# Three stages led by a residual: the sum of squares moves from TensorE to GpSimd, inputs are mixed four tiles ahead, v is turned later

## The chip, the cores and the metric

The kernel runs on one core of a Trainium2 chip. The time is that of one execution on the device in microseconds (us); lower is better. The kernel before takes 2156.86 us, the median of three runs (2155.21 to 2158.61).

## The reference

One sequence of 512 tokens, 1024 channels, float32. Two blocks follow one another; the second is the one that the change touches:

```python
def second_block(x, norm_gains, ...):
    for i in range(2):
        h = _rmsnorm(x, norm_gains[i, 0])
        h = _rwkv7_time_mix(h, ...) if i == 0 else _sgu_mixer(h, ...)
        x = x + _rmsnorm(h, norm_gains[i, 1])
        h = _rmsnorm(x, norm_gains[i, 2])
        h = (silu(h @ w_gate[i]) * (h @ w_up[i])) @ w_down[i]
        x = x + _rmsnorm(h, norm_gains[i, 3])
    return x

def _rmsnorm(x, g):
    return x * rsqrt(mean(x * x, axis=-1) + 1e-6) * g

def _sgu_mixer(x, w_in, b_in, ln_w, ln_b, ws, bs, w_out):
    u, v = split(gelu(x @ w_in + b_in), 2)
    v = layer_norm(v, ln_w, ln_b)
    s = per block of 128 tokens and group of 128 channels: ws_masked[g] @ v + bs[g]
    return (u * s) @ w_out
```

In the time mix, six inputs are mixed out of each token and the one before it, `x + (shift(x) - x) * mix`; three of them go through products of 1024 x 1024 for r, k and v.

## The kernel before

Activations stand with channels on partitions: a tile is 128 channels x 512 tokens, and 1024 channels are eight tiles (KD). A product `h @ w` is cut into units: one unit gives 128 output channels from all eight input tiles, into one PSUM bank. For precision, weights and activations are each split into a high and a low half; a tile of a unit is three matmuls (lines 247 to 249: high x high, low activation x high weight, high activation x low weight). SyncE loads a unit's weights four units ahead; ScalarE takes the high half (`split_hi`, line 226), VectorE the low half (`split_lo`, line 232), both in two slots, so unit n+2 is split once unit n is done. Nothing reorders the work: each engine has its own queue, written out by hand, and takes it strictly in that order; semaphores join the queues.

Three stages begin with a residual: the two GLUs of the second block (`ffn1`, `ffn2`, class `FFN` with `conv` false) and the gate (`pe_gate`, `act_gate`, `dve_gate`). Each of them begins with a *lead* (class `Lead`): for each tile k of x, VectorE scales the previous stage's output (`scale`, line 1235), adds it into x (`add`, line 1240), and takes the low half of x times gain (`dve_lo`, line 415); ScalarE takes the high half (line 411) and then the square (line 435). The norm's factor 1/rms is not needed for the products themselves; it multiplies their results. So TensorE starts on units 0 and 1 as tiles come (`two_units`, line 258: unit 1 lags unit 0 by LAG = 3 tiles), and after each step it also adds the square of one tile over partitions by a product with a matrix of ones (`pe_sum_of`, line 441; each such product shows as a pair of matmuls). When eight are done, VectorE makes the mean (line 446), ScalarE the root, VectorE the reciprocal (line 351), and it waits through all of that in its queue. In a GLU its next operations are the scaled unit 0 (line 1497) and the low half of unit 3's weights. In the gate it scales unit 0 (line 2987), ScalarE takes its Gelu (line 2933) and after it the high half of unit 3's weights, and VectorE the low half.

The gate's units 0 to 7 give v, units 8 to 15 give u. Each tile of v is turned to tokens on partitions: four transposes on TensorE (`turn_v`, line 2866), a copy by ScalarE (`turned`, line 2926) and a row sum by VectorE (`summed`, line 2991). Units 2 to 8 each have such a turn after their first four tiles; it waits for the Gelu of the tile and for the copy of the turn before, with the rest of the unit behind it in TensorE's queue. After the last turn come the mean and variance of v, and the first spatial products (line 2876) behind unit 10.

In the time mix, r, k and v (p = 0, 1, 2) have eight units each. While the last unit of p runs, VectorE mixes the inputs of p+1 (`mix`, line 1658; low half line 1666, which is issued behind the mix of the next tile), ScalarE takes the high halves (line 1709). N_AHEAD = 5 tiles go ahead of the split of unit 1's weights and of the copy that frees the bank of unit 1 (line 1728); the rest follows. TensorE runs units 0 and 1 of p+1 by `two_units`, and waits for the bank at step LAG.

Class `Norm` (line 274) is the other way to sum squares, in use elsewhere in the kernel: GpSimd adds the squares of tiles 0 to 6 (`pool_sum`, line 320), and two products of ones sum that and the square of tile 7 (`pe_sums`, line 328).

Of the kernel before, what the change touches and what calls it, by code (L numbers as in the profile page):

```python
# [29 lines left out]
KD = D // P  # L30
# [88 lines left out]
def build(nc, A, out):  # L119
# [137 lines left out]

    def two_units(pe, ats, kts, dsts, rhs_hi, rhs_lo, k_ready, norm=None):

        for step in range(kts + LAG):  # L260
            for at, dst, k in zip(ats, dsts, (step, step - LAG)):
                if 0 <= k < kts:
                    if at is ats[0]:
                        k_ready(k)
                    unit_products(pe, at, kts, dst, rhs_hi, rhs_lo, True, True, ks=[k])
            if norm is not None and 1 <= step <= kts:
                norm.pe_sum_of(pe, step - 1)
# [977 lines left out]
    class Lead:  # L1245
# [15 lines left out]
        def act(self, act):  # L1261
            for k in range(KD):
                self.half.act_hi(act, k)
                self.norm.act_square(act, k)

    class FFN:

        def __init__(self, tag, at0, before, gains, shift, w_gate, w_up, w_down, conv, out_gains, final=False):  # L1270
# [19 lines left out]
            if conv:  # L1290
                self.norm = LeadNorm(x_tile, KD, before)
                self.split = Split(x_tile, KD, gains, shift, hi, lo, lambda eng: None)
                self.pe_ready = self.split.pe_ready
            else:
                self.norm = LeadNorm(x_tile, KD, before.ready)
                self.lead = Lead(before, gains, hi, lo, self.norm)
                self.pe_ready = self.lead.half.pe_ready
# [38 lines left out]
        def pe(self, pe):  # L1336
            c = self.c0

            def up(i, last):
                for q in range(2):  # L1340
                    p = i * 2 + q
                    if not isinstance(i, int) or p >= 2:
                        pe.wait_ge(ft_ready.sem, p + (c[ft_ready] - 1))
                    hi, lo = lambda k: self.h_hi[:, k, :], lambda k: self.h_lo[:, k, :]
                    if isinstance(i, int) and p == 0:
                        two_units(pe, [self.at_up(i, g) for g in range(2)], KD, [bank[g][:, :] for g in range(2)],
                                  hi, lo, self.pe_ready(pe), None if self.conv else self.norm)
                        continue
                    for g in range(2):
                        unit_products(pe, self.at_up(i, 2 * q + g), KD, bank[2 * q + g][:, :], hi, lo, True, True)  # L1350

# [181 lines left out]
        def pool(self, pool):  # L1533

            c = self.c0

            def up(i, last):
                for q in range(2):
                    p = i * 2 + q
                    pool.wait_ge(s_act.sem, p + (c[s_act] + 1))  # L1540
                    pool.tensor_tensor(sq[:, q, :], sq[:, q, :], rstd[:, :], ALU.mult).then_inc(s_scaled.sem, 1)  # L1541

            loop(pool, N_UP, up)
            self.norm_o.pool_sum(pool)
# [86 lines left out]

    N_AHEAD = 5

# [103 lines left out]
    def pe_time_mix(pe):  # L1737
# [18 lines left out]
        def body(p):  # L1756
            if p:
                pe.wait_ge(rkv_ready, p * KD - 1)

                def ready(k):  # L1760
                    pe.wait_ge(xs_ready, p * KD + k + 1)
                    if k == LAG:
                        pe.wait_ge(rkv_ready, p * KD)

                two_units(pe, [at_rkv(p, o) for o in range(2)], KD, [bank[4 + o][:, :] for o in range(2)],
                          lambda k: xs_hi[:, k, :], lambda k: xs_lo[:, k, :], ready)
            for o in range(2, KD):
# [1056 lines left out]
    us_ready, us_hi, us_split = sem("us_ready"), sem("us_hi"), sem("us_split")  # L2824
    norm_g = LeadNorm(x_tile, KD, ffn1.ready)
    lead_g = Lead(ffn1.res, gains_of(4), lambda k: gh_hi[:, k, :], lambda k: gh_lo[:, k, :], norm_g)
# [6 lines left out]
    w_gu = A["sgu_w_in_2"].rearrange("a k n -> (a k) n")  # L2833
    N_GU = 2 * KD
    TILES_IN = {KD + 3: (0, 1), KD + 4: (2, 3), KD + 5: (4,), KD + 6: (5,), KD + 7: (6,)}
    out_gu = Project(o_gu, at_g0.plus(2 * KD), A["sgu_w_out_2"].rearrange("a k n -> (a k) n"), us_h, us_l,
# [17 lines left out]
    def pe_gate(pe):  # L2854
# [38 lines left out]
        def sum_ws():  # L2893
            pe.wait_ge(wsT_ready, 3)
            pe.wait_ge(bs_ready, 2)
            for h in range(2):
# [3 lines left out]
        two_units(pe, [at_g(n) for n in range(2)], KD, [bank[n][:, :] for n in range(2)], hi, lo,  # L2900
                  lead_g.half.pe_ready(pe), norm_g)
        for n in range(2, N_GU):
            unit(n, range(0, 4))
            if n <= KD:
                turn_v(n - 1 if n > 2 else 0)
            if n == N_GU - 1:
                spatial(KD - 1)
            unit(n, range(4, KD))
            if n == 2:
                turn_v(1)  # L2910
            if n == 3:
                turn_ws()
# [8 lines left out]
    def act_gate(act):  # L2921
# [23 lines left out]
        for n in range(N_GU):  # L2945
            if 2 <= n <= KD:
                if n == 3:
                    turned(1)
                turned(n - 1 if n > 2 else 0)
            if n == KD:  # L2950
# [30 lines left out]
    def dve_gate(dve):  # L2981
# [58 lines left out]
        for n in range(N_GU):  # L3040
            if 2 <= n <= KD:
                if n == 3:
                    summed(1)
                summed(n - 1 if n > 2 else 0)
            if n == KD:
# [85 lines left out]
    def _(pool):  # L3131
# [5 lines left out]
        out_tm.norm_o.pool_sum(pool)  # L3137
        ffn1.pool(pool)
        out_gu.norm_o.pool_sum(pool)
        ffn2.pool(pool)  # L3140
# [76 lines left out]
```

## Time and profile before

| | |
|---|---|
| median of three runs | 2156.86 us |
| profiled execution | 2153.75 us |
| its span, first to last instruction | 2151.6 us |
| TensorE matmuls, share of the span | 93% |
| VectorE | 50% |
| ScalarE | 36% |
| GpSimd | 11% |
| mean granted TensorE clock | 0.957 |

The profile is of one execution. Engines: PE is TensorE (PEld its weight loads), DVE VectorE, ACT ScalarE, POOL GpSimd. L247 is line 247 of the kernel. In a row, `out<-in` are tiles by the program's names, and a bracket at its end gives the idle time of the engine before the instruction and what ended it. A granted clock of 1.00 is 2.4 GHz, 0.50 is 1.2 GHz.

### The profile page before, as it was taken

How to read it: one execution, taken by the hardware profiler on the slowest of the kernel's cores; microseconds unless marked ns; L12 is line 12 of the kernel's file. 1: busy time of each engine (PE TensorE's matmuls, PEld its weight loads, DVE VectorE, ACT ScalarE, POOL GpSimd, SP SyncE). 2: the span in 40 equal slices, each digit the busy share in tenths (PEclk: the TensorE clock that was granted, in tenths of full speed). 3: DMA queues.
4: the chain of work that ended last, by engine and by line, in shares of the span. 5: the costliest groups of instructions: out<-in, count | busy, mean ns of one | idle time of the engine just before them, and what ended most of it. 6: DMA issues, size and time to landing. Idle time of an engine off the chain costs nothing.

```text
span 2151.6 us, 35024 instructions
## 1 busy us (share of the span) xinstructions
PE 1997.0 (93%) x14351; PEld 1565.1 (73%) x14351; DVE 1080.3 (50%) x1579; ACT 782.1 (36%) x1237; POOL 239.3 (11%) x269
## 2 busy tenths in 40 slices
PE   7998989999997998899979899999979989999997
PEld 5776768888883666677757588888847858888885
DVE  6777764555226643687742644432264554444323
ACT  4334333333221334566624333332244343333221
POOL 1100000000024000222211011110100001111100
PEclk8989989999998999799989899999989999999998
DMA  9544223333321222000002133343222213333320
GB/s 297 176 123 124 87 59 97 91 94 108 103 83 51 69 79 71 7 10 9 5 26 69 57 94 94 97 120 94 80 59 69 87 50 98 97 97 105 108 81 39
DMA packets 311053, 181.02 MB, mean 84 GB/s; under 512 B 16382, under 2 KB 303764, under 8 KB 310933
## 3 DMA queue, kind: packets, MB, share of 16 engines
q1 hardware_dynamic: 305506, 162.29, 25.7%
q0 software_dynamic: 4608, 16.78, 2.5%
q8 instruction: 92, 1.51, 0.3%
q10 hardware_dynamic: 818, 0.21, 0.0%
q14 instruction: 29, 0.23, 0.0%
HBM read 177.16 MB, written 2.10 MB: 83 GB/s over the span
## 4 chain that ended last, share of the span: by engine, by line
PE 60%; DVE 5%; issue 5%; ACT 2%; POOL 1%; DVEq 0%; ACTq 0%; POOLq 0%
PE bank L247 15%; PE bank L248 15%; PE bank L249 15%; PE bank L1951 4%; PE bank L441 1%; PE bank L1743 1%; PE bank L2432 1%; DVE rstd L351 1%; PE bank L2426 1%; PE bank L2533 1%; ACT whi L226 1%; POOL gsq L1449 1%; PE bank L2643 0%; PE bank L2644 0%; PE bank L2419 0%
## 5 line engine op out<-in xcount | busy, mean ns | idle before, releaser
L232 DVE TENSOR_TENSOR wlo<-raw,whi 128x1024 fp32r<-128x1024 f32 (+1 forms) x262 | 340.3, 1299 | 731.6 <-ACT whi L226 731.5
L226 ACT ACTIVATE whi<-raw 128x1024 fp32r<-128x1024 f32 (+1 forms) x262 | 293.1, 1119 | 759.0 <-PE bank L249 751.2
L247 PE MATMUL bank<-fh_hi,whi 128*128 128x512 f32 x1056 | 421.0, 399 | 24.7 <-DVE fh_lo L415 17.3
L248 PE MATMUL bank<-fh_lo,whi 128*128 128x512 f32 x1056 | 414.7, 393 | 0.0
L249 PE MATMUL bank<-fh_hi,wlo 128*128 128x512 f32 x1056 | 414.7, 393 | 0.0
L247 PEld LDWEIGHTS bank<-fh_hi,whi 128*128 128x128 f32 x1056 | 199.2, 189 | 82.9 <-DVE fh_lo L415 28.2
L248 PEld LDWEIGHTS bank<-fh_lo,whi 128*128 128x128 f32 x1056 | 199.5, 189 | 44.8 <-issue 2.2
L249 PEld LDWEIGHTS bank<-fh_hi,wlo 128*128 128x128 f32 x1056 | 199.1, 189 | 44.0
L248 PE MATMUL bank<-f_lo,whi 128*128 128x512 f32 x528 | 205.4, 389 | 0.0
L247 PE MATMUL bank<-f_hi,whi 128*128 128x512 f32 x528 | 205.4, 389 | 0.0
L249 PE MATMUL bank<-f_hi,wlo 128*128 128x512 f32 x528 | 205.4, 389 | 0.0
L1541 POOL TENSOR_TENSOR sq<-sq,rstd 128x512 f32<-128x512 f32 x44 | 80.1, 1822 | 457.6 <-ACT sq L1404 457.6
L247 PEld LDWEIGHTS bank<-f_hi,whi 128*128 128x128 f32 x528 | 99.1, 188 | 20.7
L249 PEld LDWEIGHTS bank<-f_hi,wlo 128*128 128x128 f32 x528 | 99.1, 188 | 20.7
L248 PEld LDWEIGHTS bank<-f_lo,whi 128*128 128x128 f32 x528 | 99.1, 188 | 20.3
L1995 POOL TENSOR_TENSOR MTb<-MT,m_level 128x256 f32<-128x256 f32 x80 | 63.5, 821 | 349.6 <-DVE MT L2255 295.5
L1406 ACT ACTIVATE f_hi<-tmp 128x512 f32 (+1 forms) x66 | 41.8, 633 | 153.3 <-DVE tmp L1507 153.3
L247 PE MATMUL bank<-xs_hi,whi 128*128 128x512 f32 x192 | 77.6, 404 | 5.3 <-ACT rkv L1728 4.0
L249 PE MATMUL bank<-xs_hi,wlo 128*128 128x512 f32 x192 | 75.9, 395 | 0.0
L248 PE MATMUL bank<-xs_lo,whi 128*128 128x512 f32 x192 | 75.8, 395 | 0.0
L1510 DVE TENSOR_TENSOR f_lo<-tmp,f_hi 128x512 f32 (+1 forms) x66 | 45.7, 693 | 58.4 <-ACT f_hi L1406 58.4
L1507 DVE TENSOR_TENSOR tmp<-bank,sq 128x512 f32<-128x512 f32 x66 | 45.5, 689 | 55.1 <-POOL sq L1541 54.7
(418 smaller groups left out, 3100.2 us busy)
## 6 DMA issues: line engine op xcount, KB each, us to landing
raw<-in_w_up_dram SPq DMA_DIRECT2D x44, 512.0 KB, 3.8
raw<-in_ffn_w_gate_dram SPq DMA_DIRECT2D x44, 512.0 KB, 3.8
raw<-in_ffn_w_up_dram SPq DMA_DIRECT2D x44, 512.0 KB, 3.8
raw<-in_ffn_w_down_dram SPq DMA_DIRECT2D x32, 704.0 KB, 4.5
late<-in_ada_w_dram POOLq DMA_DIRECT2D x32, 512.0 KB, 4.2
raw<-in_rwkv_w_rkv_dram SPq DMA_DIRECT2D x24, 512.0 KB, 4.0
raw<-in_w_down_dram SPq DMA_DIRECT2D x16, 704.0 KB, 4.6
early<-in_ada_w_dram SPq DMA_DIRECT2D x16, 512.0 KB, 14.7
```

What stands on the lines that cost most here:

```text
L226: act.activation(whi[:, at.slot, 0:kts * P], raw_unit(at, kts), ACT.Copy).then_inc(hi_ready, 1)
L232: dve.tensor_tensor(wlo[:, at.slot, 0:kts * P], raw_unit(at, kts), whi[:, at.slot, 0:kts * P].bitcast(F32), ALU.subtract).then_inc(lo_read ...
L247: pe.matmul(dst, hi, rhs_hi(k), start=first and k == 0, stop=False)
L248: pe.matmul(dst, hi, rhs_lo(k), start=False, stop=False)
L249: mm = pe.matmul(dst, lo, rhs_hi(k), start=False, stop=last and k == kts - 1)
L351: dve.reciprocal(self.rstd, self.var).then_inc(rstd_ready.sem, 1)
L1406: act.activation(tile_at(self.f_hi, p), ft[:, q, :], ACT.Copy).then_inc(fhi_ready.sem, 1)
L1507: dve.tensor_tensor(ft[:, q, :], bank[2 * q + 1][:, :], acc[:, q, :], ALU.mult)\
L1510: dve.tensor_tensor(tile_at(self.f_lo, p), ft[:, q, :], tile_at(self.f_hi, p).bitcast(F32), ALU.subtract).then_inc(f_ready.sem, 1)
L1541: pool.tensor_tensor(sq[:, q, :], sq[:, q, :], rstd[:, :], ALU.mult).then_inc(s_scaled.sem, 1)
L1951: mm = pe.matmul(q[k][0], q[k][1], q[k][2], start=True, stop=True)
L1995: POOLm.done(pool.tensor_tensor(MTb[:, i % 2, e, :, :], MT[:, e, :, :], m_level[:, i + 1:i + 2, :].to_broadcast([P, NT, CH]), ALU.mult), f ...
```

## The change

In `ffn1`, `ffn2` and the gate, `LeadNorm` becomes `Norm`: GpSimd makes six adds a stage, at the head of its queue for the stage, and TensorE two products of ones instead of eight, which stand inside unit 2: behind its fourth tile in a GLU (SUM_AT), behind its third in the gate. In the time mix N_AHEAD is 4, and the lag of `two_units` there is 4 tiles instead of 3, for p = 1 and 2. In the gate the turns of v are spread anew: turn 0 in unit 3 behind its sixth tile, turn 1 behind unit 3, turns 2 and 3 in unit 4 behind tiles 3 and 6, and turn n-1 in units 5 to 8 behind tile 6 instead of 4; ScalarE's copies and VectorE's sums follow the same table, TURNS_IN.

```diff
-    def two_units(pe, ats, kts, dsts, rhs_hi, rhs_lo, k_ready, norm=None):
+    def two_units(pe, ats, kts, dsts, rhs_hi, rhs_lo, k_ready, norm=None, lag=LAG):
-        for step in range(kts + LAG):
-            for at, dst, k in zip(ats, dsts, (step, step - LAG)):
+        for step in range(kts + lag):
+            for at, dst, k in zip(ats, dsts, (step, step - lag)):
...
+    SUM_AT = 4
...
-                self.norm = LeadNorm(x_tile, KD, before.ready)
+                self.norm = Norm(x_tile, KD, before.ready)
...
-                                  hi, lo, self.pe_ready(pe), None if self.conv else self.norm)
+                                  hi, lo, self.pe_ready(pe))
                         continue
                     for g in range(2):
+                        if isinstance(i, int) and p == 1 and g == 0 and not self.conv:
+                            at, dst = self.at_up(i, 2), bank[2][:, :]
+                            unit_products(pe, at, KD, dst, hi, lo, True, True, ks=range(0, SUM_AT))
+                            self.norm.pe_sums(pe)
+                            unit_products(pe, at, KD, dst, hi, lo, True, True, ks=range(SUM_AT, KD))
+                            continue
...
+            self.norm.pool_sum(pool)
...
-    N_AHEAD = 5
+    N_AHEAD, XS_LAG = 4, 4
...
-                    if k == LAG:
+                    if k == XS_LAG:
                         pe.wait_ge(rkv_ready, p * KD)
...
-                          lambda k: xs_hi[:, k, :], lambda k: xs_lo[:, k, :], ready)
+                          lambda k: xs_hi[:, k, :], lambda k: xs_lo[:, k, :], ready, lag=XS_LAG)
...
-    norm_g = LeadNorm(x_tile, KD, ffn1.ready)
+    norm_g = Norm(x_tile, KD, ffn1.ready)
...
+    TURNS_IN = {3: (0,), 4: (1, 2, 3), **{n: (n - 1,) for n in range(5, KD + 1)}}
...
-                  lead_g.half.pe_ready(pe), norm_g)
+                  lead_g.half.pe_ready(pe))
         for n in range(2, N_GU):
-            unit(n, range(0, 4))
-            if n <= KD:
-                turn_v(n - 1 if n > 2 else 0)
+            unit(n, range(0, 3))
+            if n == 2:
+                norm_g.pe_sums(pe)
+            if n == 4:
+                turn_v(2)
+            unit(n, range(3, 6))
+            if n in TURNS_IN:
+                turn_v(TURNS_IN[n][-1])
             if n == N_GU - 1:
                 spatial(KD - 1)
-            unit(n, range(4, KD))
-            if n == 2:
+            unit(n, range(6, KD))
+            if n == 3:
                 turn_v(1)
-            if n == 3:
                 turn_ws()
...
+        norm_g.pool_sum(pool)
```

## Rows read from the trace of the kernel before

**Rows 1.** Page, part 4: the chain that ended last, shares by line.
```profile
PE bank L247 15%; PE bank L248 15%; PE bank L249 15%; PE bank L1951 4%; PE bank L441 1%; PE bank L1743 1%; PE bank L2432 1%; DVE rstd L351 1%; PE bank L2426 1%; PE bank L2533 1%; ACT whi L226 1%; POOL gsq L1449 1%; PE bank L2643 0%; PE bank L2644 0%; PE bank L2419 0%
```

**Rows 2.** Chain in order of time, first GLU's lead: start us, us, what.
```profile
1195.30 0.43 PE bank L248
...
1202.02 0.86 PE bank L441 x2
...
1215.25 0.23 PE bank L247
...
1220.68 0.38 PE bank L247
```

**Rows 3.** Timeline of VectorE, first GLU's lead: start us, us, instruction.
```profile
1190.07 0.69 DVE L1240 TENSOR_TENSOR x<-x,tmp 128x512 f32<-128x512 f32 x1
...
1191.55 0.75 DVE L415 SCALAR_TENSOR_TENSOR fh_lo<-x,vecs,fh_hi 128x512 fp32r<-128x512 f32 x1
...
1193.70 0.75 DVE L415 SCALAR_TENSOR_TENSOR fh_lo<-x,vecs,fh_hi 128x512 fp32r<-128x512 f32 x1
...
1208.97 0.75 DVE L415 SCALAR_TENSOR_TENSOR fh_lo<-x,vecs,fh_hi 128x512 fp32r<-128x512 f32 x1 [0.88 <-ACT fh_hi L411]
```

**Rows 4.** Timelines of VectorE and GpSimd at 872 us, and one lone GpSimd add.
```profile
872.38 1.22 DVE L2249 TENSOR_TENSOR X<-X,eye 128x512 f32<-128x512 f32 x1
873.52 1.21 DVE L2191 TENSOR_TENSOR E_t<-L_t,tmp 128x512 f32<-128x512 f32 x1
...
873.01 2.31 POOL L1995 TENSOR_TENSOR MTb<-MT,m_level 128x256 f32<-128x256 f32 x2
...
661.07 1.27 POOL L317 TENSOR_TENSOR sq_sum<-sq_sum,sq 128x512 f32<-128x512 f32 x1
```

**Rows 5.** Timeline of VectorE behind the lead of the first GLU.
```profile
1213.90 0.69 DVE L446 TENSOR_SCALAR var<-bank 128x512 f32<-128x512 f32 x1 [0.67 <-PE bank L441]
1215.29 3.35 DVE L351 RECIPROCAL rstd<-var 128x512 f32<-128x512 f32 x1 [0.70 <-ACT var L326]
...
1219.29 1.22 DVE L232 TENSOR_TENSOR wlo<-raw,whi 128x1024 fp32r<-128x1024 f32 x1
```

**Rows 6.** Gate: timelines of VectorE, TensorE, ScalarE, then waits (total us, times, longest).
```profile
1596.26 0.69 DVE L446 TENSOR_SCALAR var<-bank 128x512 f32<-128x512 f32 x1 [0.67 <-PE bank L441]
...
1603.54 1.23 DVE L232 TENSOR_TENSOR wlo<-raw,whi 128x1024 fp32r<-128x1024 f32 x1 [1.81 <-ACT whi L226]
...
1602.54 0.66 PE L2866 MATMUL bank<-ident,o_gu 128*128 128x128 f32 x4 [2.21 <-ACT o_gu L2933]
...
1607.73 0.47 PE L247 MATMUL bank<-gh_hi,whi 128*128 128x512 f32 x1
...
1619.15 1.07 ACT L2969 ACTIVATE wsT<-bank 128x512 f32<-128x512 f32 x2
...
PE bank L2866 <- ACT o_gu L2933: 4.8, 4, 2.2
...
PE bank L2866 <- ACT v_tk L2926: 1.3, 1, 1.3
```

**Rows 7.** Two stretches of the gate: us, busy by engine, granted clock, DMA.
```profile
1600.30:1603.10 2.80, 0.59 (x6) 0.56 (x6) 1.40 (x2) 1.34 (x2) 0.00 (x0) 1.00 0.00 0
1603.10:1606.50 3.40, 3.40 (x10) 2.62 (x10) 1.83 (x2) 1.44 (x3) 0.00 (x0) 0.50 0.11 21
```

**Rows 8.** Time mix, first switch: timelines of TensorE and VectorE.
```profile
757.48 0.47 PE L247 MATMUL bank<-xs_hi,whi 128*128 128x512 f32 x1 [2.00 <-ACT rkv L1728]
...
753.77 0.68 DVE L1666 TENSOR_TENSOR xs_lo<-sq,xs_hi 128x512 fp32r<-128x512 f32 x1
...
755.15 0.68 DVE L1666 TENSOR_TENSOR xs_lo<-sq,xs_hi 128x512 fp32r<-128x512 f32 x1
756.95 1.23 DVE L232 TENSOR_TENSOR wlo<-raw,whi 128x1024 fp32r<-128x1024 f32 x1 [1.11 <-ACT whi L226]
...
758.75 0.68 DVE L1666 TENSOR_TENSOR xs_lo<-sq,xs_hi 128x512 fp32r<-128x512 f32 x1
```

More of the change, by code:

```diff
@@ L2945, in act_gate @@
         for n in range(N_GU):
[L2946 to L2949, printed above, removed]
+            for k in TURNS_IN.get(n, ()):
+                turned(k)
             if n == KD:
@@ L3040, in dve_gate @@
         for n in range(N_GU):
[L3041 to L3044, printed above, removed]
+            for k in TURNS_IN.get(n, ()):
+                summed(k)
             if n == KD:
```

## The prediction

> **What bounds the kernel now.** The chain of waits comes first: nearly half of it is three lines of TensorE (L247 to L249, the three products of a tile), and the ones products of L441, which the change thins out, are 1% of it [rows 1]. So TensorE sets the end, and an edit pays where it takes TensorE time away or lets TensorE start sooner. The chain in order of time at the head of the first GLU says how much: a product takes 0.43 us at first and 0.23 later, so three of a tile (a triple) 1.3 and then 0.69, and a pair of ones 0.86 [rows 2]. The products of units 0 and 1 end at 1215.25, their "lead end", and unit 3 starts at 1220.7.
>
> The timeline of VectorE shows what TensorE waits for there. Per tile it scales, adds into x and takes the low half; the add alone is 0.69, the low halves of tiles 0 and 1 lie 2.15 apart, and that of tile 7 starts at 1208.97 [rows 3]. Unhindered it would start at 1191.55 + 7 x 2.15 = 1206.6. So 2.4 us of this lead are waits that the ones products make (ScalarE's square waits for their slot, and its high half stands behind the square). The lead is VectorE's work almost without a gap, and TensorE is nearly as long: two triples and a pair are 2.24 a tile. The leads of the gate and of the second GLU repeat this.
>
> **The change: the sum of squares in three leads.** Eight pairs of ones a stage become two; 3 x 6 x 0.86 = 15.5 us of TensorE work go. In their place GpSimd makes six adds a stage. The same add alone takes 1.27 [rows 4]. Is it hidden beside VectorE? Not by the rows: where GpSimd's two multiplications from 873.01 (half as wide) meet VectorE's X<-X,eye and E_t<-L_t,tmp, each one ends only after the other engine's, in turns; E_t took 1.21, where an operation of that kind and width takes 0.69 [rows 3, 4]. All three VectorE operations of the lead read two tiles from SBUF as those do. So each add takes its turn inside the lead: between 1.04 (twice the 0.52 that the half-wide one cost) and 1.27 (all of it); I take 1.1, near the lower end because that one is a cost measured on VectorE. Square k ends while VectorE takes the low half of tile k, so all six adds, the sixth included, come ahead of tile 7's low half: +6.6, less the 2.4 of waits that go, is +4.2 for that low half.
>
> The Trainium skill has a rule that speaks against this edit (SBUF — State Buffer, Who interferes with whom): a VectorE instruction with two SBUF inputs and a GpSimd one that reads SBUF hold their shared port as an exclusive lock for the whole instruction. By it each add would cost its whole duration, so 7.6 a stage instead of 6.6, and the kernel 3 us more than I forecast. On the exclusion itself the trace agrees with it, in the 1.21 above.
>
> After tile 7's low half, two_units has five triples left and no ones: 3.5 to 3.8 us at 2.4 GHz, 6.5 to 6.8 at 1.2, where it has 5.5 now (1209.7 to 1215.25). So the lead end moves by 4.2 - 1.8 = +2.4 or by 4.2 + 1.1 = +5.3. The lead starts at the lower level today [rows 2]; it will have gaps of TensorE in every tile, since a tile then takes 3.2 and its six products 1.4 or 2.6, so I expect the level to rise only behind it. I take +3.9, between.
>
> **The sums now end inside unit 2.** Today they end with the lead; from there VectorE makes the mean at 1213.90, the reciprocal at 1215.29 (3.35), one scaled tile, and only then the low half of unit 3's weights, ready at 1220.51, since its queue is in order [rows 5]. Unit 3 starts at 1220.7: just in time, 5.5 after the lead end. This chain of 6.7 us is not shortened. After the change it starts four triples and two pairs behind the lead end, at +4.5, and unit 3 can start at +11.2, while unit 2 is done at +7.2. That is 5.7 later for unit 3, with TensorE idle for 4 us. Queued behind the waiting VectorE instructions are the weights of units 3 and 4 and tile 0 of the GLU; loads hang on the low halves, but each has three units of TensorE time. Idling has a price of its own: after 2.2 us of it in the gate the granted clock was 1.00 in the stretch to 1603.10 and 0.50 in the next 3.4 us, all of it busy, worth 1.7 us [rows 6, 7]. I take 1.7 for each GLU (0 to 2.5).
>
> Each of the two GLU stages: +3.9 + 5.7 + 1.7 = +11.3.
>
> **The gate.** The lead is alike: +3.9. The chain from the sums is longer here: mean at 1596.26, low half of unit 3's weights ready at 1604.77, 8.5 us, because ScalarE's Gelu stands ahead of the high half [rows 6]. The lead end today is two triples behind the mean's start, 1597.6, and unit 3 starts at 1607.73, 10.1 later, since a turn of v waits 2.2 us inside unit 2, and the slow stretch follows. After: sums at +3.8 (three triples, two pairs), unit 3 at +12.4: 2.3 later. Turns 0 and 1, now behind unit 3's start instead of ahead of it, bring 0.8 (two turns of 0.66, each overlapping what follows: an estimate). The later turns: besides the 2.2 there are 2.6 us in three waits for a Gelu, and 1.3 in one for a copy [rows 6]. Six tiles ahead instead of four give 1.4 us, so the three waits go: -2.6. But turn 2 now stands behind turn 1 and two copies of 1.07 on ScalarE [rows 6]: its wait of 1.3 becomes 2.2, +0.9. And turn 7, 1.4 us later in its unit, starts the mean and variance that the first spatial products wait for: what its own wait gives comes back there, +1.4. Sum: 3.9 + 2.3 + 0.8 - 2.6 + 0.9 + 1.4 = +6.7. A slow stretch stands there before and after.
>
> **The mixed tiles.** At each of two switches in the time mix TensorE waits 2.0 for a bank, with its copy on ScalarE behind five high halves [rows 8]. With four, the copy and the weights of unit 1 come a tile earlier, 1.39 (low halves at 753.77 and 755.15): the weights' low half moves from 756.95 to 755.56. But the low half of tile 3, at 755.15 ahead of the weights, now stands behind them and the next mix, as that of tile 4 does at 758.75, 1.80 after the weights: 757.36, ready at 758.04, so the bank's wait becomes one for tile 3. Tile 4's low half follows 1.39 later at 758.75, unchanged. TensorE goes on with tile 4 when it does today, but with a lag of four it has not yet done unit 1's first triple. +0.7 a switch, +1.4 (bounds: -4.0, both bank waits gone with nothing in their place, and +2).
>
> **Sum.** 2 x 11.3 + 6.7 + 1.4 = +30.7. The profiled execution took 2153.75 us (span 2151.6), 3.1 under the median of 2156.86; the median goes to 2187.
>
> **Rivals.** (1) GpSimd's adds cost VectorE nothing, only the late sums do. For it: its adds of the kernel before have no VectorE neighbour that lost time. Against it: the turns in [rows 4]. Then tile 7's low half comes 2.4 early, the lead end 4.2; a GLU stage is -4.2 + 5.7 = +1.5, +3.2 with the slow stretch, the gate -1.4, the mix +1.4: +3 to +6.4, 2160 to 2163.
>
> (2) The other side: the leads are bound by TensorE, and the lead end comes earlier by all eight pairs that stand in it, 8 x 0.86 = 6.9. Then a GLU is -6.9 + 5.7 = -1.2, the gate -4.1, the mix 0: -6.5, about 2150. For it: the chain goes through L441 in the lead, and 2.24 exceeds 2.15. Against it: the point from which it decides is a lead end 5.7 earlier, 1209.5 in the first GLU, and even an unhindered VectorE (low half of tile 7 ready at 1207.35, then five triples) allows 1210.8.
>
> (3) TensorE stays at 1.2 GHz through each lead end and longer after each idle: leads +5.3 with adds at 1.27 (+1.0), 2.5 for each idle, 1.7 for a second slow stretch in the gate: 2 x 14.5 + 10.8 + 2 = +42, 2199. It is the upper edge of the forecast, as +21 (leads +2.4, idle at nothing, mix at 0), 2178, is its lower.
>
> **How the numbers follow.** The forecast with both edges has 0.78, rival 1 0.12, rival 2 0.06, and 0.04 is for cancellations that I don't see. What a measurement of this kernel can tell from no change is about 0.2%, 4.3 us. Slower: 0.78 and most of rival 1, 0.85; within: the rest of rival 1 and the unseen, 0.09; faster: rival 2, 0.06. The range runs from rival 1's upper end, 2163, to 2198; the forecast's own is 2178 to 2198.
>
> **What would show it.** In the three leads: VectorE operations of 1.1 to 1.9 us beside GpSimd adds, low halves 3.2 apart from tile 2 on (2.15 under rival 1). A wait of TensorE of some 4 us ahead of unit 3 in both GLUs and 5 in the gate, ended by the low half of its weights, with a granted clock of 0.50 behind it. In the time mix a wait for xs_lo in place of that for the bank. No waits of turns 4, 6 and 7, and one ahead of the first spatial product. The forecast is wrong if the lead ends no later than now, or if unit 3's weights are ready before unit 2 is done.

## The result: slower by 1.8%, at the upper edge of the range

The kernel after takes 2197.98 us (median of four runs, 2195.11 to 2198.37) beside 2157.74 for the kernel before on the same chip: a ratio of 1.0181, interval 1.0166 to 1.0196. A second measurement on another chip gave 2192.12 (five runs) beside 2156.26, 1.0161 (1.0147 to 1.0176). So the change costs 36 to 40 us, where the prediction's sum was 30.7 and its time 2187. The profiled execution after took 2198.01 us (span 2195.9, mean granted clock 0.941), 44.3 more span than the one before.

Page of the kernel after: busy time by engine, and shares of the chain of waits by line, the answer to [rows 1].

```profile
PE 2008.4 (91%) x14315; PEld 1577.6 (72%) x14315; DVE 1099.5 (50%) x1579; ACT 781.8 (36%) x1237; POOL 262.6 (12%) x287
...
PE bank L247 15%; PE bank L248 15%; PE bank L249 15%; PE bank L1960 4%; DVE x L1240 2%; DVE rstd L351 1%; PE bank L2441 1%; PE bank L1752 1%; PE bank L2435 1%; PE bank L2542 1%; DVE fh_lo L415 1%; ACT fh_hi L411 1%; POOL gsq L1457 0%; ACT whi L226 0%; PE bank L2652 0%
```

The ones products (L441) have left the chain; VectorE's add into x (L1240), not among its first fifteen before, holds 2%. TensorE made fewer products and was busy longer: the clock. Lines behind the head of class `FFN` stand 8 to 14 further down than before.

**The first GLU's lead.** Timeline of VectorE, after (start us, us, instruction), then that of GpSimd; the answers to [rows 3, 4].

```profile
1206.61 0.69 DVE L1240 TENSOR_TENSOR x<-x,tmp 128x512 f32<-128x512 f32 x1
...
1208.09 0.75 DVE L415 SCALAR_TENSOR_TENSOR fh_lo<-x,vecs,fh_hi 128x512 fp32r<-128x512 f32 x1
1208.76 1.76 DVE L1240 TENSOR_TENSOR x<-x,tmp 128x512 f32<-128x512 f32 x1
...
1211.31 0.75 DVE L415 SCALAR_TENSOR_TENSOR fh_lo<-x,vecs,fh_hi 128x512 fp32r<-128x512 f32 x1
...
1227.45 0.75 DVE L415 SCALAR_TENSOR_TENSOR fh_lo<-x,vecs,fh_hi 128x512 fp32r<-128x512 f32 x1 [0.79 <-ACT fh_hi L411]
```

```profile
1208.70 1.27 POOL L317 TENSOR_TENSOR sq_sum<-sq 128x512 f32<-128x512 f32 x1 [15.08 <-ACT sq L300]
1211.87 1.32 POOL L317 TENSOR_TENSOR sq_sum<-sq_sum,sq 128x512 f32<-128x512 f32 x1 [1.90 <-ACT sq L300]
```

Once GpSimd's first add has started (1208.70), VectorE's add that follows takes 1.76 instead of 0.69, and the low halves come 3.22 apart instead of 2.15. Groups of instructions by line say it for the whole kernel: 24 of the 32 adds into x lie in the three leads and 18 of these meet an add of GpSimd; their line grew by 19.6 us, 1.09 for each of the 18. Before, then after (busy us, mean ns):

```profile
L1240 DVE TENSOR_TENSOR x<-x,tmp 128x512 f32<-128x512 f32 x32 | 21.8, 685 | 0.1
```

```profile
L1240 DVE TENSOR_TENSOR x<-x,tmp 128x512 f32<-128x512 f32 x32 | 41.4, 1295 | 0.1
```

**Behind the lead.** Timelines of VectorE and TensorE, after, the answers to [rows 5, 2], and two stretches (us, busy time of each engine, granted clock, DMA share, GB/s), the answer to [rows 7].

```profile
1236.54 0.69 DVE L344 TENSOR_SCALAR var<-bank 128x512 f32<-128x512 f32 x1 [4.83 <-PE bank L339]
1237.93 3.35 DVE L351 RECIPROCAL rstd<-var 128x512 f32<-128x512 f32 x1 [0.70 <-ACT var L326]
...
1241.93 1.22 DVE L232 TENSOR_TENSOR wlo<-raw,whi 128x1024 fp32r<-128x1024 f32 x1
```

```profile
1231.80 0.47 PE L247 MATMUL bank<-fh_hi,whi 128*128 128x512 f32 x1
...
1243.20 0.80 PE L247 MATMUL bank<-fh_hi,whi 128*128 128x512 f32 x1 [3.92 <-DVE wlo L232]
```

```profile
1206.00:1218.50 12.50, 7.87 (x15) 4.31 (x15) 11.99 (x14) 5.39 (x9) 4.09 (x4) 0.50 0.00 0
1218.60:1231.80 13.20, 8.48 (x34) 5.87 (x34) 9.79 (x9) 4.78 (x7) 3.71 (x3) 1.00 0.01 1
...
1243.20:1249.30 6.10, 6.10 (x14) 4.84 (x15) 3.21 (x4) 1.58 (x2) 1.07 (x1) 0.50 0.30 89
1249.30:1255.00 5.70, 5.70 (x26) 4.70 (x25) 1.23 (x1) 1.58 (x2) 1.46 (x1) 1.00 0.31 89
```

The lead ends at 1231.80 (unit 2's first product); unit 3 waits 3.92 for the low half of its weights, and TensorE then works at the lower level for 6.1 us. The clock had already risen inside the lead, at about 1218.5, with TensorE idle a third of the time.

**Gate and time mix.** Gate, after: TensorE's waits, the answers to [rows 6], and waits by line (total us, times, longest).

```profile
1637.94 0.80 PE L247 MATMUL bank<-gh_hi,whi 128*128 128x512 f32 x1 [5.16 <-DVE wlo L232]
1651.38 0.63 PE L2876 MATMUL bank<-ident,o_gu 128*128 128x128 f32 x4 [2.04 <-ACT v_tk L2940]
```

```profile
PE bank L2876 <- ACT v_tk L2940: 2.0, 1, 2.0
...
PE bank L2886 <- DVE v_tk L3019: 1.4, 2, 1.2
```

The 4.8 us in four waits for a Gelu have left the list; what stands in it now is the wait of turn 2 and that of the spatial products. Time mix, first switch, after: TensorE, then VectorE, then two stretches, the answers to [rows 8].

```profile
759.34 0.50 PE L247 MATMUL bank<-xs_hi,whi 128*128 128x512 f32 x1 [2.63 <-DVE xs_lo L1675]
...
760.73 0.50 PE L247 MATMUL bank<-xs_hi,whi 128*128 128x512 f32 x1 [0.42 <-DVE xs_lo L1675]
```

```profile
756.80 1.23 DVE L232 TENSOR_TENSOR wlo<-raw,whi 128x1024 fp32r<-128x1024 f32 x1 [1.11 <-ACT whi L226]
...
758.60 0.68 DVE L1675 TENSOR_TENSOR xs_lo<-sq,xs_hi 128x512 fp32r<-128x512 f32 x1
```

```profile
759.34:764.60 5.26, 4.83 (x13) 3.53 (x14) 4.73 (x7) 1.91 (x4) 0.00 (x0) 0.68 0.32 96
...
808.90:815.80 6.90, 5.88 (x14) 4.37 (x15) 5.72 (x9) 2.53 (x4) 0.00 (x0) 0.51 0.25 76
```

The wait is now one for xs_lo, 2.63 instead of 2.00, and the clock falls behind it at both switches.

**Where the time went.** The span cut at low halves of weights (L232) that stand at the same place of the program in every kernel; us, from the profiled execution of each. "Blocks" are the scan blocks between the time mix and its output products, whose code the change does not touch. The last column is worked out from the records of the granted clock: the time at the lower level inside the blocks.

| kernel | switches | blocks | GLU 1 | gate | GLU 2 | at 1.2 GHz in the blocks |
|---|---|---|---|---|---|---|
| before | 74.35 | 323.94 | 56.10 | 90.86 | 55.70 | 54.6 |
| after | 79.24 | 332.24 | 67.16 | 98.79 | 66.76 | 75.1 |
| after, second chip | 79.27 | 328.66 | 65.67 | 97.99 | 65.93 | 64.9 |
| after less before | +4.9 | +4.7, +8.3 | +9.6, +11.1 | +7.1, +7.9 | +10.2, +11.1 | |

The five columns make +36.6 and +43.2; the spans differ by 35.0 and 44.3 (the rest is the head of the program and the first block, which move by 1 to 3 us between executions of one kernel too).

### The profile page after: what moved, and what is told of

Same layout as the page of the kernel before. It is cut to its first block, busy times and chain, and to the rows that moved or that the text cites. A ratio compares the mean times of both kernels' runs of the same rounds, so it can differ in the third digit from the quotient of the medians.

```text
span 2195.9 us, 34988 instructions
## 1 busy us (share of the span) xinstructions
PE 2008.4 (91%) x14315; PEld 1577.6 (72%) x14315; DVE 1099.5 (50%) x1579; ACT 781.8 (36%) x1237; POOL 262.6 (12%) x287
## 4 chain that ended last, share of the span: by engine, by line
PE 58%; DVE 7%; issue 5%; ACT 3%; POOL 1%; DVEq 0%; ACTq 0%; POOLq 0%
PE bank L247 15%; PE bank L248 15%; PE bank L249 15%; PE bank L1960 4%; DVE x L1240 2%; DVE rstd L351 1%; PE bank L2441 1%; PE bank L1752 1%; PE bank L2435 1%; PE bank L2542 1%; DVE fh_lo L415 1%; ACT fh_hi L411 1%; POOL gsq L1457 0%; ACT whi L226 0%; PE bank L2652 0%
## 5 line engine op out<-in xcount | busy, mean ns | idle before, releaser
L232 DVE TENSOR_TENSOR wlo<-raw,whi 128x1024 fp32r<-128x1024 f32 (+1 forms) x262 | 340.2, 1299 | 735.8 <-ACT whi L226 735.8
L317 POOL TENSOR_TENSOR sq_sum<-sq_sum,sq 128x512 f32<-128x512 f32 x40 | 56.9, 1424 | 202.2 <-ACT sq L305 131.9
L247 PE MATMUL bank<-gh_hi,whi 128*128 128x512 f32 x128 | 56.5, 441 | 20.6 <-DVE gh_lo L415 15.5
```

The lines of the kernel that those rows point to most:

```text
L232: dve.tensor_tensor(wlo[:, at.slot, 0:kts * P], raw_unit(at, kts), whi[:, at.slot, 0:kts * P].bitcast(F32), ALU.subtract).then_inc(lo_read ...
L247: pe.matmul(dst, hi, rhs_hi(k), start=first and k == 0, stop=False)
L317: pool.tensor_tensor(sq_sum[:, :], sq[:, 0, :] if k == 1 else sq_sum[:, :], sq[:, k % 2, :], ALU.add)\
```

## The experiments

**The kernel before, once more**, on the chip of the next three runs.

> The kernel before, once more, for its profile alone. The stretch from the last split of the time mix to the first split of the output projection behind the blocks (low halves of weights 817.08 to 1146.69 before, 329.6 us; 337.8 us after, +8.2, with no line of it changed). Theory: this stretch has many small matmuls, TensorE drops to 1.2 GHz in it at places that differ from execution to execution; this profile shows it with another length than 329.6, by 1 us or more, in the same code. Rival: the stretch is the same in every execution of the kernel before, 329.6 within 0.5, and the +8.2 is a consequence of the change.

Measured: 2159.04 us in one run, beside 24 runs of the kernel before from 2151.34 to 2166.01 (median 2157.22). Its stretches were 74.38, 327.36, 56.10, 90.89 and 55.68: all but the blocks repeat within 0.04 us, the blocks within 3.4 (58.0 us at 1.2 GHz in them), as the theory expected. In the runs below, stretches that are not edited lie between 55.60 and 56.20 us in the first GLU and between 89.42 and 91.06 in the gate, where the low stretch behind turn 0's wait is not in every execution; smaller differences than these, 0.6 and 1.6, say nothing.

**The time mix edit alone.**

```diff
-    N_AHEAD = 5
+    N_AHEAD, XS_LAG = 4, 4
```

> The time mix's edit alone (four tiles ahead, lag of four). Theory: a wait of 2.6 us instead of 2.0 at each switch, one triple later at its end, and a slow stretch of the clock behind it, as in the profile after: +2.2 and +2.7, so about +5 us, ratio 1.0023; the blocks add what they like. Rival: the edit also pushes the blocks behind it, +8 more: +13 us, ratio 1.006.

Measured: 2163.54 us (11 runs), 1.0033 (1.0023 to 1.0044). The switches take 79.24, +4.9, as in the whole change; the blocks 328.51. So this edit costs 4.9 us by itself, and in its profiled execution the untouched blocks are 1.1 to 4.6 us longer than in the two of the kernel before. By the medians it costs 6.3, 1.4 more than its switches: the rival's 13 is not there.

**The new sums in the two GLUs alone** (`Norm` there, `LeadNorm` kept in the gate).

```diff
-                self.norm = LeadNorm(x_tile, KD, before.ready)
+                self.norm = Norm(x_tile, KD, before.ready)
...
+                            self.norm.pe_sums(pe)
```

> The sums moved to GpSimd and into unit 2 in the two GLUs alone, gate and time mix as before. Theory: each GLU loses what its stretch lost in the profile after, 11.0 us, whatever stands ahead of it: +22 us, ratio 1.0102. Rival: part of that is brought in by the later arrival and the clock at the stage's head, so under +16 us, ratio under 1.0075.

Measured: 2177.12 us, 1.0082 (1.0065 to 1.0099). The GLU stretches are 65.76 and 67.18, +9.7 and +11.5, 21.1 us together; the whole change has 19.8 and 22.1 there. The switches stay at 74.42. The median's 19.9 us are under the expected 1.0102, which lies outside the interval, and the rival's 1.0075 lies in it; it is the stretches that speak for the theory. (The gate, not edited here, took 89.47.)

**The turns of v alone.**

```diff
+    TURNS_IN = {3: (0,), 4: (1, 2, 3), **{n: (n - 1,) for n in range(5, KD + 1)}}
```

> The new places of the turns of v alone, with the eight products of ones in the gate's lead as before. Theory: the wait of 2.2 us in unit 2 and the slow stretch behind it go, unit 3 starts 7.2 behind the lead end instead of 10.1 (-2.9), turns 0 and 1 come later (+0.8), the waits of turns 4, 6, 7 go (-2.6), turn 2 waits longer (+0.9), the first spatial product waits (+1.4): -2.4 us, ratio 0.9989. Rival: all of it comes back at the first spatial product, which hangs on turn 7: within 0.5 us, ratio 1.0000.

Measured: 2156.56 us (12 runs), 0.9997 (0.9986 to 1.0008): no difference that can be told. The gate's stretch is 87.50, 3.4 shorter than in the two profiles of the kernel before and 1.9 to 3.6 shorter than where other runs leave the gate alone. So the new sums cost the gate 10.5 to 11.3 us, what they cost a GLU, and the turns give 1.9 to 3.6 of them back.

**The whole change, once more**, on the chip of the next three runs.

> The changed kernel once more. Theory: the blocks' stretch differs from execution to execution in one and the same code (323.9 and 327.4 us in two profiles of the kernel before, 332.2 in that of the changed one), so most of the +8.3 there was chance, and more rounds bring the ratio from 1.018 towards the sum of the touched stretches, 4.9 + 21 + 7.9 = 34 us, 1.016; this profile's blocks lie under 332. Rival: the blocks are slower because of the change: 332 again, ratio 1.018 or more.

Measured: 2192.12, 1.0161, as the theory expected, with the blocks at 328.66; its stretches stand above.

**GpSimd writes without reading.** Each of its adds in the three leads is a memset of the same tile, with the same waits; the sum of squares is left out of these norms.

```diff
-            self.norm.pool_sum(pool)
+            self.norm.pool_lead(pool)
...
+                pool.memset(sq_sum[:, :], 1.0).then_inc(acc_step.sem, 1)
```

> The changed kernel with GpSimd's six operations a lead kept in place, in order and with their waits, but only filling the sum's tile instead of reading and adding (the sum of squares is left out). Theory: the adds cost the lead because their reads exclude VectorE's two-input operations: the add into x falls from 1.76 to 0.69 us, the low halves stand 2.15 apart instead of 3.2, tile 7's comes 6.5 earlier in each lead, 15 to 19 us off the changed kernel: 2179 to 2183. Rival: the lead waits for the chain of square, slot and GpSimd's turn: the pace stays at 3.2, and the time within 3 us of the changed kernel's.

Measured: 2177.49 us, 1.0088 (1.0070 to 1.0107), 14.6 less than the whole change on this chip, where 15 to 19 were expected. VectorE's timeline and GpSimd's in the first GLU's lead:

```profile
1208.84 0.75 DVE L423 SCALAR_TENSOR_TENSOR fh_lo<-x,vecs,fh_hi 128x512 fp32r<-128x512 f32 x1
1209.51 0.68 DVE L1248 TENSOR_TENSOR x<-x,tmp 128x512 f32<-128x512 f32 x1
...
1210.98 0.75 DVE L423 SCALAR_TENSOR_TENSOR fh_lo<-x,vecs,fh_hi 128x512 fp32r<-128x512 f32 x1
```

```profile
1209.38 0.53 POOL L330 MEMSET sq_sum<- 128x512 f32 x1 [1.57 <-ACT sq L300]
```

The add is back at 0.68 while a GpSimd instruction runs beside it, and the low halves at 2.14. The GLUs take 59.16 and 59.40, 6.5 to 8.0 less than in the whole change; what stays, +3.1 and +3.7 over the kernel before, is the price of the late sums. That is rival 1 built, and its +3.2 for a GLU was right; its condition was not.

**The pair of sums at the head of unit 2**, not behind its fourth tile (in the gate its third).

```diff
-    SUM_AT = 4
+    SUM_AT = 0
```

> The changed kernel with the two products of ones at the head of unit 2 in all three stages. Theory: unit 3 hangs on the end of the sums by a fixed chain (6.7 us in a GLU, 8.5 in the gate), so it starts as much earlier as the sums end: four triples, 2.76 us, in each GLU, the wait of 3.9 us falls to 1.2; three triples, 2.07, in the gate: -7.6 us in all, and up to 3 more where the clock then does not drop: 2187 to 2190. Rival: GpSimd's last adds or the fourth unit's own needs hold it, the wait stays: within 2 us of the changed kernel.

Measured: 2177.63 us, 1.0088 (1.0070 to 1.0107), 14.5 less than the whole change on this chip, more than the 7.6 to 10.6 expected. Unit 3's wait in the first GLU, TensorE:

```profile
1235.94 0.50 PE L247 MATMUL bank<-fh_hi,whi 128*128 128x512 f32 x1 [1.20 <-DVE wlo L232]
```

With 1.20 us of idling in place of 3.92, the product behind it takes 0.50 instead of 0.80: the clock did not fall there. Unit 3 starts 2.8 us earlier in the GLUs and 2.2 in the gate, as expected; the rest is mostly the clock. The GLUs are 61.54 each, 4.1 to 5.6 less, the gate 94.88, 3.1 to 3.9 less; against the profile of the same chip the three stretches give 11.6 of the 14.5. By the median the place of the two products was worth as much as the contention (14.5 and 14.6 us), by the GLUs' stretches two thirds of it.

**Leads at the full clock, with the turns.** The kernel before with the turns, and ten products of constants (their results are unused) ahead of each lead, in TensorE's wait.

```diff
+            pe.matmul(bank[5][:, 0:n_vec], ones[:, :], vecs[:, 0:n_vec], start=True, stop=True)
...
+                keep_warm(pe)
```

> The kernel before with the new turns of v, and ten products of ones with a constant tile (results not used) in TensorE's 8 us of idle time ahead of each of the three leads. Theory: each lead of the kernel before starts at 1.2 GHz, where TensorE and not VectorE sets the pace, and the squares then wait for it; at 2.4 GHz from the first tile on the lead ends 2.3 us earlier, 7 us in three stages, and with the turns' 3.4 the kernel is 8 to 10 us faster than the kernel before: 2147 to 2149, ratio 0.9955 to 0.9963. Rival: VectorE sets the lead's pace at either clock, or the clock falls all the same: only the turns' gain, ratio 0.9985 to 1.0.

Measured: 2150.99 us (8 runs), 0.9972 (0.9960 to 0.9984). Faster than the kernel before, by less than expected: the gate stays as with the turns alone (87.41), and the GLUs gain only 0.4, which is within what the first one varies without an edit, and 1.2. TensorE's timeline and a stretch of the first GLU's lead:

```profile
1199.89 0.79 PE L247 MATMUL bank<-fh_hi,whi 128*128 128x512 f32 x1 [1.18 <-DVE fh_lo L415]
```

```profile
1199.80:1203.20 3.40, 3.31 (x6) 1.99 (x7) 3.27 (x6) 0.73 (x1) 0.00 (x0) 0.50 0.00 0
```

It began the lead at the higher level, lost it behind two waits of 1.2 for the first low halves, and had it again 3.4 us later; so it went in the gate. In the second GLU it kept the higher level, and tile 7's low half came 15.84 behind tile 0's instead of 17.05.

**The time mix edit, delayed**, by three such products ahead of the last unit of v; and **the kernel before, delayed** by two there.

```diff
+                if p == 2 and o == KD - 1:
+                    keep_warm(pe, 3, 6)
```

> The time mix edit alone, with three products of constants (their results are unused; 0.66 us each at the full clock) ahead of the last unit of v, so that the scan blocks behind the time mix start some 2 us later still. In the five profiles without the mix edit the blocks open with a low granted clock at 20.2 us (for 6.8) and at 30.5 us (for 6.8) behind their first product; in the five with it, at 18.7 us (for 20.5). Theory (the blocks begin at another place of the clock's pattern because they start 4.9 us later): a total shift of some 7 us gives the pattern of the kernel before again, two stretches of 6.8 at about 20 and 30 us, and the blocks take 326 to 328 us. Rival (the mix edit does it in another way, by the low clock ahead of the blocks): the pattern stays as with the mix edit alone, one stretch of some 20 us at 18.7, blocks 328.5 us or more.

> The kernel before with two products of constants (results unused, 0.66 us each) ahead of the last unit of v, nothing else. Theory (the clock's pattern in the blocks follows the moment at which they start): a delay of 1.3 to 1.5 us brings the pattern that the mix edit brought, one stretch of low granted clock of some 20 us that begins some 18.7 us behind the blocks' first product, and the blocks take 328 to 330 us instead of 324 to 327. Rival (it is the mix edit's own low clock at the end of the time mix): the two stretches of 6.8 us at 20.2 and 30.5 us stay, blocks 324 to 327 us.

Measured: 2154.21 and 2159.94 us, one run each (13 runs of the kernel before: median 2156.69). Stretches from 18.6 to 39.4 us behind the blocks' first product: of the kernel before, of the time mix edit alone, of that edit delayed, and of the kernel before delayed (granted clock third from the end).

```profile
871.00:891.80 20.80, 17.09 (x371) 14.78 (x371) 11.35 (x26) 11.12 (x29) 8.38 (x10) 0.67 0.01 2
```

```profile
876.17:896.97 20.80, 18.02 (x339) 15.88 (x343) 9.51 (x20) 9.91 (x25) 8.09 (x10) 0.51 0.01 2
```

```profile
875.06:895.86 20.80, 16.86 (x371) 14.56 (x371) 11.64 (x27) 11.36 (x29) 8.38 (x10) 0.67 0.01 2
```

```profile
874.80:895.60 20.80, 18.04 (x335) 15.89 (x339) 9.49 (x20) 9.87 (x25) 8.08 (x10) 0.51 0.01 2
```

On the pattern both theories hold. A delay of the kernel before, with nothing else changed, brings the pattern of the time mix edit (0.51, blocks 329.55 where 328 to 330 was expected); a longer delay of that edit brings back the pattern of before (0.67, blocks 322.20, under the 326 to 328 expected). Which pattern the blocks open with follows the moment at which they start, not what was edited. How much that costs is shown for the opening alone: over all 14 profiled executions the same VectorE instruction comes 42.8 to 43.2 us behind the blocks' first product in the one pattern and 44.1 to 44.3 in the other, 1.3 us later. The rest of the blocks' difference lies in later low stretches. In all, the blocks took 320.7 to 329.8 us with the one pattern and 328.5 to 335.1 with the other.

**Ones products first.** The kernel with warm leads and turns; the product of ones of tile k-1 stands ahead of the step's triples.

```diff
         for step in range(kts + LAG):
+            if norm is not None and 1 <= step <= kts:
+                norm.pe_sum_of(pe, step - 1)
             for at, dst, k in zip(ats, dsts, (step, step - LAG)):
```

> The kernel with the change's turns of v, the norms of the kernel before and the constant products ahead of each lead (median 2150.99, 0.9972 of the kernel before), and in each lead the product of ones of tile k-1 issued ahead of the step's two triples instead of behind them. Theory: TensorE waits in each step for the low half of tile k anyway and can make the sum of tile k-1 in that wait; ScalarE's squares then find their slot free, the low half of tile 7 starts up to 2.4 us earlier, the three leads end 1.5 to 2.3 us earlier each: 2144 to 2147 us, a ratio of 0.994 to 0.9955. Rival (VectorE alone sets the pace of the lead, ScalarE's wait hides beside it): the time stays, 0.997.

Measured: 2149.70 us (8 runs), 0.9964 (0.9952 to 0.9976). VectorE's low halves of tiles 0, 1 and 7 in the first GLU's lead:

```profile
1199.50 0.75 DVE L415 SCALAR_TENSOR_TENSOR fh_lo<-x,vecs,fh_hi 128x512 fp32r<-128x512 f32 x1
1201.64 0.75 DVE L415 SCALAR_TENSOR_TENSOR fh_lo<-x,vecs,fh_hi 128x512 fp32r<-128x512 f32 x1
...
1214.51 0.75 DVE L415 SCALAR_TENSOR_TENSOR fh_lo<-x,vecs,fh_hi 128x512 fp32r<-128x512 f32 x1 [0.79 <-ACT fh_hi L411]
```

Tile 7 now comes 15.01 behind tile 0 (17.42 before, 17.08 with the warm leads alone), all seven steps 2.14 or 2.15, and the clock stays up through all three leads. The stretches gain 2.4, 0.7 and 1.1 over the kernel with warm leads alone, 4.2 in all, under the 4.5 to 6.9 expected. The theory's mechanism holds, but the time missed its 2144 to 2147 by more than that: in the profiled execution (2152.42 us, the second longest of the eight) the blocks have the other pattern (331.42 us, 5.0 more), and the clock fell at the second switch (+1.2).

**The time mix begun warm**: ten products of constants also in the wait of 7.3 us ahead of it.

> The kernel with ones products first in the lead, and ten products of constants (results unused) also in TensorE's wait of 7.3 us ahead of the time mix. Theory: TensorE begins the time mix at the full clock and gains 1 to 2 us there; but every stage behind shifts against the clock's pattern, which may move the blocks by 3 us either way: between 2 us slower and 4 us faster than the kernel with ones first alone. Rival: VectorE sets the pace at the head of the time mix, no gain from the clock there, the same time within 1 us apart from the blocks.

Measured: 2144.40 us (6 runs), 0.9934 (0.9919 to 0.9949), the fastest kernel of this study, 5.3 us under the one before it where at most 4 were expected. TensorE at the head of the time mix, without and with these products:

```profile
675.86 8.51 PE L1751 MATMUL bank<-tmp,rkv 128*64 128x512 f32 x16 [7.30 <-DVE tmp L1686]
684.30 0.50 PE L247 MATMUL bank<-xs_hi,whi 128*128 128x512 f32 x1
```

```profile
678.98 3.67 PE L1751 MATMUL bank<-tmp,rkv 128*64 128x512 f32 x8 [0.62 <-DVE tmp L1686]
...
686.77 0.50 PE L247 MATMUL bank<-xs_hi,whi 128*128 128x512 f32 x1
```

From the first small product to the first triple behind it: 8.44 without, 7.79 with. Waits for VectorE's tmp take the place of the slow products, and little of the gain comes from there, as the rival has it. In the profiled executions its blocks took 320.74 us against 331.42 and its gate 88.28 against 86.68: the blocks are more than the whole gain. Only 1.1 of their 10.7 us lies in the opening pattern; why the later low stretches are fewer is not shown.

## Why the prediction was right, and where it was not

**Right: what bounds the lead, and by how much.** The forecast took turns of VectorE and GpSimd at 1.1 per add, low halves 3.2 apart, and tile 7's low half 4.2 later. Measured: 1.09, 3.22, and 21.51 - 17.42 = 4.1. The 2.4 us of waits that the ones products make in the lead before [rows 3] were there too: with warm leads and the ones products first they go, and tile 7 comes after 15.01, where the prediction reckoned 7 x 2.15. The memset run shows that VectorE does not wait for GpSimd's being at work: beside an instruction that only writes, its add loses nothing.

The Trainium skill (SBUF — State Buffer, Who interferes with whom) has VectorE's two-input instruction wait for a GpSimd instruction that reads SBUF, and for that only; the memset agrees, at 0.68. By its rule that the port is held for the whole instruction, VectorE's add, which starts 0.06 to 0.11 behind a GpSimd add of 1.27 to 1.33, would have lost some 1.2, an estimate; it lost 1.07 to 1.09, and the measurement decides.

**Right: the late sums.** Unit 3 was forecast 5.7 later against the lead end, with some 4 us of idling. From lead end to unit 3 it was 5.47 before and is 11.40 after, +5.9, with 3.92 idle. In the gate the forecast was 12.4 behind the lead end; it is 12.6, with 5.16 idle.

**Wrong in size: the lead end.** The forecast was +3.9, between +2.4 and +5.3. From tile 0's low half, the lead ends (unit 2's first product starts) 23.53 later before and 25.86 after: +2.3 (gate +2.4, second GLU +2.7). The step that failed is "I expect the level to rise only behind it": the clock rose in the middle of the lead, at about 1218.5, although TensorE had gaps in every tile. The term for the clock behind unit 3, taken as 1.7, made up for some of it on the first chip: it was what is left of the stretches, 11.1 - 8.3 = 2.8 in the first GLU and 11.1 - 8.6 = 2.4 in the second. On the second chip, with 1.3 and 1.6, it did not. So a GLU costs 9.6 to 11.1 where 11.3 was forecast.

**Right in sum only: the gate.** Forecast +6.7, measured +7.1 and +7.9. Unit 3 starts 4.8 later, not 6.2 (the lead's term). The waits of turns 6 and 7 (1.17 and 1.18), and one of 0.26 that was turn 3's and not turn 4's, have gone, turn 2's is 2.04 (2.2 forecast), the spatial products' 1.2 (1.4 forecast). What was missed is "A slow stretch stands there before and after": after, the lower level stands for 6.8 us, 3.9 of them behind unit 3's start, where before it stood for 3.4 behind turn 0's wait; on the first chip it comes again for 3.4 behind turn 2's wait.

**Wrong: the time mix, +4.9 instead of +1.4.** The step "+0.7 a switch" was right as a wait: tile 3's low half follows the weights 1.80 later, as forecast, and the wait grew from 2.00 to 2.63. Left out was what the same prediction priced in the GLU: the clock falls behind such an idle. The 2.00 before was not followed by a fall; 2.63 (with another 0.42 behind it at the first switch) is: the mean clock is 0.68 and 0.51 in the stretches behind the two switches. Over all profiles the clock fell at all 12 waits of some 2.63 and at 2 of the 16 of some 2.00, those two in the last two kernels above. 2 x 0.6 us of waiting cost 2 x 2.4. The upper bound of +2 that was given for this term was too low for the same reason.

**Missing: the blocks, +4.7 and +8.3.** The prediction has no term for code that the change does not touch. The edit in the time mix shifts the start of the blocks, and with that the pattern of low clock in which they open; the two delays show it. That is worth 1.3 us. The rest lies in the later low stretches (from 97 us behind the blocks' start on), which differ between executions of one kernel too: 323.94 and 327.36 us before, 332.24 and 328.66 after. What sets them stays open.

With the mix at 4.9 and the blocks at 4.7 to 8.3, the sum of 30.7 becomes 39 to 43; the leads, 1.2 to 1.6 short of their term each, take 4.3 off, and the clock in the gate and behind unit 3 of the GLUs gives some of it back: the 36.6 and 43.2 that the five columns make.

**The rivals.** Rival 2 (leads bound by TensorE) fell: the lead ends later. Rival 1 had the right price for a condition that did not hold. Rival 3, the upper edge at 2199, has nearly the measured time and not its cause: the leads rose early to 2.4 GHz; what filled the range was the switches and the blocks. The prediction's two figures for that edge differ, 2199 and 2198, and the first chip's 2197.98 lies just inside the lower one: that is luck, as two terms were missed and the short leads made up for a part.

## What to carry to other kernels

Before an addition moves from TensorE to GpSimd, look whether VectorE paces that stage with operations of two SBUF inputs: here each 1.3 us add on GpSimd took 1.07 to 1.09 us from VectorE, six times in each lead, against 0.86 of TensorE time saved, part of which was in its waits anyway. An early place in a queue for the product that a long chain hangs on (mean, root, reciprocal, weights) is worth more than the product costs, and a wait of TensorE must be priced with the clock behind it. The better answer to the same waits was to leave the sums on TensorE and to issue each of them where TensorE waits.

## What the runs showed of the hardware

A stretch of small products that VectorE and ScalarE interrupt, as the blocks are, takes a granted clock that depends on when they start: 0.67 or 0.51 in the same 20.8 us, by a delay of some 1.3 or 2 us ahead of them. In each of the 14 profiled executions, the low stretches 18 to 40 us into it began within half a us of one of two patterns, fixed to the blocks' first product. Counted from the low half of weights at which the switches begin, the blocks start at 104.0 to 104.9 us with the first pattern, at 105.3 to 105.4 and 108.9 with the second, and at 110.9 with the first again. Over all profiles the blocks took 320.7 us (44 us at 1.2 GHz) to 335.1 (79 us), 0.4 us for each us at the lower level. The Trainium skill (TensorE: Matmul & The Clock Gate, What's actually happening) calls what the clock's monitor watches free-running, so that the transition varies from run to run. In the opening of these blocks it hardly did, and there the measurement decides: five executions of four kernels without the time mix edit had the low stretches at 20.1 to 20.3 and 30.3 to 30.6 us, five of four kernels with it one at 18.7 to 18.8, whatever their heads had taken (99 to 105 us up to the same low half of weights). The program may fall into step with the clock, as its pace depends on it; no run tests that. Which low stretches come further behind does vary from run to run.
